# Gate products of an mLSTM layer: four 32-column products side by side replaced by one 128-column accumulation

## What was changed

The gate weights are laid out 128 columns wide, with each gate already on its final output row (rows 0-3, 32-35, 64-67, 96-99) and zeros between. The 12 products of a head and span (3 sources x 4 channel tiles) accumulate into all 128 rows of one bank. The constant matrix, the summing product and its signal are gone; the bias is added to `gacc` directly, in one instruction over 768 tokens.

```diff
--- before.py
+++ after.py
@@ -34,7 +34,6 @@
 NC = T // CH
 BLK = 2048
 HC = 257
-GW = 32
 RAW, SPL = 2, 2
 NACC = 4
 LAGGED = tuple(f"acc_free{b}" for b in range(NACC))
@@ -103,12 +102,14 @@
     seq.append(("split", "xm0", blocks(w_in[:, :512])))
     for h in range(4):
         c, after = slice(512 * h, 512 * (h + 1)), slice(512 * (h + 1), 512 * (h + 2))
-        gate = np.zeros((1, P, 12, GW), wif.dtype)
+        gate = np.zeros((1, P, 12, P), wif.dtype)
         for t in range(3):
             for d in range(2):
-                gate[0, :, 4 * t:4 * t + 4, 8 * d:8 * d + 8] = wif[d, t, c].reshape(4, P, 8).transpose(1, 0, 2)
+                part = wif[d, t, c].reshape(4, P, 8).transpose(1, 0, 2)
+                gate[0, :, 4 * t:4 * t + 4, 64 * d:64 * d + 4] = part[:, :, :4]
+                gate[0, :, 4 * t:4 * t + 4, 64 * d + 32:64 * d + 36] = part[:, :, 4:]
         g = np.zeros((1, P, BLK), wif.dtype)
-        g[:, :, :12 * GW] = gate.reshape(1, P, -1)
+        g[:, :, :12 * P] = gate.reshape(1, P, -1)
         if h < 3:
             seq.append(("split", f"xm{h + 1}", blocks(w_in[:, after])))
         seq += [("split", f"q{h}", blocks(x["m_w_q_2"][0, h], 512, 4)),
@@ -176,10 +177,6 @@
     c["causal"] = np.where(i[None] <= i[:, None], 0.0, -1e30)
     c["pick"] = (i[:, None] < 48) & (i[:, None] // 16 != 1) & (i[:, None] % 16 == np.arange(16)[None])
     c["slide"] = np.arange(30)[None] == 14 + i[:, None] // 64
-    gate_row = 64 * (t[None, :16] // 8) + 32 * (t[None, :16] // 4 % 2) + t[None, :16] % 4
-    c["gates"] = np.zeros((P, P))
-    for j in range(4):
-        c["gates"][GW * j + np.arange(16), gate_row[0]] = 1.0
     c["later"] = np.where(i[:, None] <= i[None], 0.0, -1e30)
     c["epsn"] = np.full((P, 1), NORM_EPS)
     c["zero"] = np.zeros((P, 1))
@@ -2536,12 +2533,12 @@
                     pe.wait_ge(w_full[r % RAW], (r // 2 + 1) * 16)
                     if h:
                         pe.wait_ge(*PE.need(sem("gates_read")))
-                    wg = wraw[:, r % RAW, :12 * GW].rearrange("p (k c) -> p k c", k=12)
+                    wg = wraw[:, r % RAW, :12 * P].rearrange("p (k c) -> p k c", k=12)
                     for b, (t0, nt_) in zip((4, 5), spans):
                         for j, src in enumerate((qx, kx2, xm)):
                             for m in range(4):
-                                o = pe.matmul(ps[GW * m:GW * m + GW, b, :nt_], wg[:, 4 * j + m], src[:, m, t0:t0 + nt_],
-                                              start=j == 0, stop=j == 2)
+                                o = pe.matmul(ps[:, b, :nt_], wg[:, 4 * j + m], src[:, m, t0:t0 + nt_],
+                                              start=j == 0 and m == 0, stop=j == 2 and m == 3)
                     o.then_inc(w_cond, 1)
                     for s in range(6):
                         b = tile_bank()
@@ -2786,7 +2783,6 @@
             h_kept = [signal(f"h_kept{i}") for i in range(HM)]
             y_in = [signal(f"y_skip_and_o_in{i}") for i in range(4)]
             y_up, o_applied, y_made, y_low = signal("y_in_psum"), signal("o_applied"), signal("y_made"), signal("y_low")
-            gates_summed = signal("gates_summed")
             x_back, squared, summed = signal("x_back"), signal("x_squared"), signal("square_summed")
 
             def all_sent(what):
@@ -2867,8 +2863,6 @@
                 def o_bank():
                     made[0] += 1
                     return [o_read.at(made[0] - NACC)] if made[0] > NACC else []
-                for b, (t0, nt_) in zip((6, 7), spans):
-                    pe.matmul(ps[:, b, :nt_], C("gates"), gacc[:, t0:t0 + nt_], start=True, stop=True).then_inc(*gates_summed.inc())
                 for j in range(8):
                     block_of(pe, firsts["o"][1] + j, 0, h2h, h2l, KT, 256, tokens=((TX, T),), bank_free=o_bank)
                     if j == 4:
@@ -2972,7 +2966,7 @@
                     act.activation(o_out[:, r], ps[:, r], ACT.Sigmoid).then_inc(*o_read.inc())
                     act.wait_ge(*o_read.at(n + 1))
                     act.dma_start(d_o[:, n], o_out[:, r]).then_inc(*o_kept[r].dma())
-                act.wait_ge(*AC.need(sem("gz_ready"), 2))
+                act.wait_ge(*AC.need(sem("gz_ready")))
                 act.activation(gl[:], gz[:], ACT.Abs).then_inc(*AC.up(sem("gl")))
                 act.wait_ge(*AC.last())
                 act.activation(gl[:], gl[:], ACT.Exp, scale=-1.0).then_inc(*AC.up(sem("gl")))
@@ -3094,11 +3088,7 @@
                     for a, b in parts:
                         view = src[:, a:b]
                         step(dve.tensor_copy(dst[:, a:b], view[:, ::-1] if d else view))
-                for b, (t0, nt_) in zip((6, 7), spans):
-                    dve.wait_ge(*gates_summed.at(b - 5))
-                    o = dve.tensor_scalar(gz[:, t0:t0 + nt_], ps[:, b, :nt_], V("bif", 0), None, ALU.add)
-                    o.then_inc(*VE.up(sem("gz_ready")))
-                dve.wait_ge(*VE.last())
+                step(dve.tensor_scalar(gz[:], gacc[:], V("bif", 0), None, ALU.add), sem("gz_ready"))
                 dve.memset(one4[:], 1.0).then_inc(*VE.up(sem("dve")))
                 dve.wait_ge(*VE.need(sem("gl"), 3))
                 step(dve.tensor_scalar(gacc[:], gz[:], 0.0, None, ALU.min))
```

## The program it belongs to

```python
v = xm.reshape(b, n, H, DH).transpose(0, 2, 1, 3).astype(jnp.float32)
wq_g = w_if[:, 0].reshape(2, H, DH, 2 * H).astype(jnp.float32)
wk_g = w_if[:, 1].reshape(2, H, DH, 2 * H).astype(jnp.float32)
wv_g = w_if[:, 2].reshape(2, H, DH, 2 * H).astype(jnp.float32)
gates = (jnp.einsum('bhne,rheg->rbng', q, wq_g) + jnp.einsum('bhne,rheg->rbng', k, wk_g)
         + jnp.einsum('bhne,rheg->rbng', v, wv_g))
li = gates[..., :H] + b_i.astype(jnp.float32)[:, None, None, :]
lf = jax.nn.log_sigmoid(gates[..., H:] + b_f.astype(jnp.float32)[:, None, None, :])
```

## The kernel as it stood

| | before |
|---|---|
| median of 3 runs | 2854.88 us (2854.03 to 2857.62) |
| the profiled execution's own time, and its span | 2854.88 us, 2852.9 us |
| mean granted TensorE clock over the run | 0.964 of full speed |
| TensorE busy | 2679.9 us (94%) |
| GpSimd busy | 1486.3 us (52%) |
| VectorE busy | 1321.2 us (46%) |
| ScalarE busy | 763.6 us (27%) |
| DMA | 353.30 MB, mean 124 GB/s |

### Profiler output for the unedited kernel

One profiled execution on the slowest core, in us unless ns is written; L12 is line 12 of the kernel. 1 busy time (PEld: TensorE's weight loads), 2 busy tenths in 40 slices (PEclk: granted clock), 3 DMA queues, 4 the chain that ended last, 5 costly groups with the idle time before them and its releaser, 6 DMA issues. The chain is left out here.

```text
span 2852.9 us, 36992 instructions
## 1 busy us (share of the span) xinstructions
PE 2679.9 (94%) x15210; PEld 2102.8 (74%) x15210; DVE 1321.2 (46%) x1834; ACT 763.6 (27%) x1408; POOL 1486.3 (52%) x474
## 2 busy tenths in 40 slices
PE   5899878999999999999999989999999999999998
PEld 4677777788887866577888878778676457878787
DVE  7746357665522314326655267264167755121211
ACT  4653321322201124423122023232224433011210
POOL 3764715677776752046777643333263026755574
PEclk9999879999999999999999989999999999999999
DMA  5221226465532221014655322222243225321221
GB/s 233 85 89 60 65 65 273 184 232 225 220 133 74 89 79 40 1 45 179 230 209 217 122 76 95 96 104 88 99 172 113 103 105 238 130 87 60 74 103 59
DMA packets 84047, 353.30 MB, mean 124 GB/s; under 512 B 26680, under 2 KB 38968, under 8 KB 46016
## 3 DMA queue, kind: packets, MB, share of 16 engines
q1 hardware_dynamic: 66048, 242.72, 23.3%
q10 hardware_dynamic: 17856, 108.54, 10.1%
HBM read 316.61 MB, written 34.60 MB: 123 GB/s over the span
## 5 line engine op out<-in xcount | busy, mean ns | idle before, releaser
L491 POOL TENSOR_TENSOR whi<-wraw,con_sb 128x2048 fp32r<-128x2048 f32 x170 | 616.7, 3628 | 1265.4 <-PE ps L547 1061.3
L493 POOL TENSOR_TENSOR wlo<-wraw,whi 128x2048 fp32r<-128x2048 f32 x170 | 802.1, 4719 | 13.3
L547 PE MATMUL ps<-hh,whi 128*128 128x512 f32 x952 | 372.6, 391 | 5.0 <-DVE hl L1763 5.0
L547 PE MATMUL ps<-hl,whi 128*128 128x512 f32 x952 | 371.1, 390 | 0.0
L547 PE MATMUL ps<-hh,wlo 128*128 128x512 f32 x952 | 371.1, 390 | 0.0
L547 PEld LDWEIGHTS ps<-hh,whi 128*128 128x128 f32 x952 | 179.2, 188 | 45.7 <-DVE hl L1763 5.4
L1979 DVE TENSOR_TENSOR midl<-rsq,midh 128x512 fp32r<-128x512 f32 x64 | 154.4, 2417 | 113.7 <-ACT midh L1937 113.7
L547 PEld LDWEIGHTS ps<-hh,wlo 128*128 128x128 f32 x952 | 179.2, 188 | 37.4
L547 PEld LDWEIGHTS ps<-hl,whi 128*128 128x128 f32 x952 | 179.2, 188 | 37.0
L547 PE MATMUL ps<-midh,whi 128*128 128x512 f32 x512 | 200.5, 392 | 0.0
L547 PE MATMUL ps<-midh,wlo 128*128 128x512 f32 x512 | 200.0, 391 | 0.0
(11 more groups left out here) (434 smaller groups left out, 5157.9 us busy)
## 6 DMA issues: line engine op xcount, KB each, us to landing
wraw<-wst SPq DMA_DIRECT2D x174, 1024.0 KB, 4.8
cond_w<-wcond ACTq DMA_DIRECT2D x68, 1024.0 KB, 4.8
first_w<-wcond SPq DMA_DIRECT2D x8, 1024.0 KB, 19.2
mod_w<-wcond SPq DMA_DIRECT2D x8, 1024.0 KB, 13.5
d_v<-ssb ACTq DMA_DIRECT2D x4, 1536.0 KB, 5.3
d_s<-ssb ACTq DMA_DIRECT2D x4, 1536.0 KB, 5.0
sld<-d_s SPq DMA_DIRECT2D x4, 1536.0 KB, 7.5
vld<-d_v SPq DMA_DIRECT2D x16, 384.0 KB, 3.4
```

Of the source, the lines that this page charges most:

```text
L491: pool.tensor_tensor(whi[:, s], wraw[:, f], C("zero").broadcast_to([P, BLK]), ALU.add).then_inc(sem("w_high"), 1)
L493: pool.tensor_tensor(wlo[:, s], wraw[:, f], whi[:, s].bitcast(F32), ALU.subtract).then_inc(w_split, 1)
L547: o = e.matmul(ps[:, b, :nt], w[:, k, mc], x[:, k0 + k, t0:t0 + nt], start=first and k == 0 and j == 0, stop=final and k == nk - 1 and j == 2)
```

## Expected

The prediction took TensorE to bound the kernel: 2854.9 us before, plus 47 us for four heads' gate products no longer side by side, minus 1 us for the summing product, gives 2901 us, between 2893 and 2908 us.

## Timing with the edit

New time over old: 1.0156, so slower.

| | before | after |
|---|---|---|
| median | 2854.45 us (4 runs, 2850.82 to 2857.62) | 2898.86 us (4 runs, 2895.68 to 2903.95) |
| ratio | | 1.0156, 95% interval 1.0142 to 1.0172 |
| span of the profiled execution | 2852.9 us | 2894.5 us |
| TensorE busy | 2679.9 us (94%) | 2725.3 us (94%) |
| VectorE busy | 1321.2 us | 1322.8 us |

What follows compares the result with a forecast made beforehand.

Steps and rivals of the forecast that it cites:

- That TensorE sets the end here: Behind the first gate stage: TensorE is busy 83.64 of 84 us, and other waits stand behind it and move with it.
- VectorE hides nothing: At the gate banks: VectorE reads them and waits for the gate products, so it covers none of TensorE's added time.
- the later load of the next weight block: Behind each gate stage: the block loads later by the added time, but score products and an already split block lie between.
- What one product costs: Gate stage: two records a product, 0.43 us each at 512 columns; a head 15.8 us in place of 4.0.
- The 0.23 us for 256 columns: Gate stage: estimated time of a 256-column record, half of 0.43 us plus a little for the wider weight load.
- The summing product: Start of the next stage: its removal takes 1.0 us off TensorE, from 2086.27 to the projection's start at 2087.24.
- VectorE and ScalarE run ahead of the projection: Next stage: with the bias added straight from SBUF, their following work runs ahead of TensorE's projection; no size given.
- The strongest rival: Gate stage: 128-wide products start every 0.11 us a record, only 1.0 us is saved, 2854 us; chance of same 0.02.

## Looking back

### Why the prediction was right, and where its steps missed

**The main cause.** Before, the four 32-column products of a source went to four groups of output rows and ran side by side: 4.01 us of TensorE for the gates of a head. With 128 columns each product takes the whole array and they run one behind another: 15.58 us. Four heads make 4 x 11.57 = 46.3 us of TensorE, in a stage that waits for TensorE: in the 84 us behind the first gate stage it is busy 83.64 us. The measured change is +44.4 us. It is the lost overlap and not the width: with 32-column weights sent to one group only, the stage took 15.60 us and the kernel 2900.63 us, as slow as with 128 columns. And with the columns, rows and weights as before, but the three products of a group in a row instead of alternating groups, the stage took 7.21 us and the kernel 2867.49 us.

**That TensorE sets the end here was right.** The forecast said that VectorE hides nothing, since it waits for the gate banks. Two rows of the waits of VectorE over the mLSTM stage, before and after (who waited for whom: us in total, times, longest us):

```profile
DVE gacc L2722 <- PE ps L2543: 84.1, 4, 46.2
```

```profile
DVE gacc L2719 <- PE ps L2540: 129.0, 4, 57.3
```

The wait grew by 44.9 us, almost exactly the change of the whole kernel: VectorE stands still for as long as TensorE works longer. TensorE's own waits in these stages did not shrink to make room: 6.3 us for ScalarE's `ssb` and 2.7 us for its `kx`, before and after. Heads started 95.9 us apart before and 107.4 us after, so the later load of the next weight block cost nothing that shows, as forecast.

**What one product costs was right, one term slightly large.** The forecast took the 0.43 us of a record from the score products, which have the shape of the new gate products, and 15.8 us for a head. Measured: 0.43 us for 512 columns and 0.22 us for 256, 15.58 us for a head. The 0.23 us for 256 columns contained a little for the wider weight load; the load, 0.19 us, fits beside the record. It shows only at the first product of a stage, where no record runs beside it (the first eight records take 1.83 us, the next eight 1.73 us). With the forecast's figures a head is 24 x 0.43 + 24 x 0.23 = 15.84 us, 0.26 us too much, 1 us over four heads.

**The summing product was worth a little more than was said, and not for the reason given.** The forecast took 1.0 us off TensorE's path at the start of the next stage (2086.27 to 2087.24), and held that VectorE and ScalarE run ahead of the projection there. The first half holds: the projection now starts where the summing product did, right behind a 1.46 us wait at the start of the stage. Its first record is also shorter now that the summing product does not stand before it. Before:

```profile
2087.24 0.80 PE L547 MATMUL ps<-h2h,whi 128*128 128x512 f32 x1
2087.87 0.40 PE L547 MATMUL ps<-h2l,whi 128*128 128x512 f32 x1
```

After:

```profile
2127.11 0.47 PE L544 MATMUL ps<-h2h,whi 128*128 128x512 f32 x1 [1.46 <-PEq L2451]
2127.41 0.39 PE L544 MATMUL ps<-h2l,whi 128*128 128x512 f32 x1
```

The next record starts 0.30 us behind it in place of 0.63 us. TensorE so saves 1.0 + 0.3 = 1.3 us. The second half does not hold. TensorE waits for VectorE's gate rows in the middle of that projection, as these rows of its waits show, before and after:

```profile
PE ps L2878 <- DVE nrow L3117: 3.3, 1, 3.3
```

```profile
PE ps L2872 <- DVE nrow L3107: 3.3, 1, 3.3
```

So at that point VectorE's chain (with ScalarE's steps in it) sets the time. It also became shorter. The bias is added from SBUF in one instruction of 0.62 us without waiting for a product, and the chain is 1.7 us ahead when it comes back from ScalarE; the instruction there then took 3.51 us in place of 3.13 us. From the start of the stage to the product that turns the gate rows it is 59.4 us before (2086.27 to 2145.65) and 58.1 us after (2127.11 to 2185.19), 1.3 us less. The experiments say the same: 59.4 us in the three that keep the summing product, 58.1 us in the one without it. Had only TensorE's part gone and VectorE's chain stayed, the wait would have grown by what TensorE saved. The sum came out because both shrank, by 1.3 us each; that the two match is luck as far as the forecast goes, since it left VectorE's chain out.

**The sum against the traces.** Gate stages +46.3 us, and from the stage's start to the first projection +44.31 us in all: the missing summing product is -1.0 us there; the score products behind each gate stage are 0.1 us shorter (20.20 in place of 20.30 us, together -0.4 us); and the making of q and k of the last head took 35.8 us in place of 36.4 us, at a granted clock of 0.96 in place of 0.94 on average; in the other four kernels traced the same work took between 35.6 and 36.3 us, so this is spread between executions. That adds up to 46.3 - 1.0 - 0.4 - 0.6 = 44.3 us. The 0.3 us at the projection's first record lies behind this stretch. The forecast was 2901 us and the median is 2898.86 us; 1 us of that difference is the 0.26 us a head above, and the rest is no larger than what differs between executions (the four runs of the kernel after lie between 2895.68 and 2903.95 us).

**The strongest rival, 0.11 us a record whatever the width, did not come.** That pace needs four column groups at work; with gate weights 64 columns wide in two groups a record takes 0.22 us, a head 7.89 us and the kernel 2868.17 us.

The Trainium skill has this in "TensorEngine Tiling (Array Packing)", section "Key Properties": different tiles can run their weight loads and matmuls in parallel. The trace agrees, with four records in 0.43 us where one alone takes 0.43 us.

### What to carry to other kernels

When an output is narrow (32 or 64 columns), look in TensorE's timeline at how many records fill the time of one: the mean length of a record (0.59 to 0.61 us for 512 columns in all of these kernels) does not change, only the distance between starts does. Padding such products to 128 columns to save a later summing product costs next to nothing in loads and everything in overlap: here 46 us against 1.3 us. Price a new shape from a group in the same profile that already has it, and put the products of different groups next to each other in the program, since the same products with three of one group in a row took 7.2 us in place of 4.0.

### What the runs showed of the hardware that was not expected

- TensorE does not start every product in the order written. With the loops of the kernel before exchanged, so that the three products of one column group stand in a row, the `qx` product of the second tile started at 1793.88 us, ahead of the `xm` product of the first (1794.31 us), which stands before it in the program. Three products worked at the same time (starts at 1794.31, 1794.34 and 1794.35 us), and a head's gate stage took 7.2 us, neither the 11.7 us worked out for starts in strict order nor the 4.0 us of full overlap.
- The overlap of column groups is nearly free of loss also for float32 weights, at two records a product: 15.60, 7.89 and 4.01 us for one, two and four groups. The Trainium skill states in "TensorEngine Tiling (Array Packing)", section "Key Properties", that a change of the tiling mode drains the engine. What the traces show at the change from 32 columns to 128 is small, about 0.2 us a head. In the kernel before, the last eight gate records of 512 columns take 0.97 us up to the first score record (1799.93 to 1800.90) in place of 0.86 us, and the score stage, the first in the other mode, is 0.1 us longer behind 32-column products (20.30 us) than behind 128-column ones (20.20 us). In the kernel after the last eight gate records take 3.43 us, as the eight before them do. With all 32-column products in one group they take 3.53 us in place of 3.43 us, and with two groups of 64 columns 1.81 us in place of 1.72 us.
